# Prompt attention by units of 128 queries and two heads of either group

## The diff under test

A unit is now 128 queries and two heads of either group, four rows of scores in all, 16 units, without a loop. The query tiles come in the order 1, 3, 5, 7, 6, 4, 2, 0. The products of group 0 (partitions 0 to 63) and group 1 (64 to 127) follow each other in turn, for scores and for values. In the value products the values are stationary and 256 columns of turned probabilities moving, so that all branches add up in one bank and the output comes out turned already. The probabilities are therefore scaled before they are turned, by GpSimd, with factors from VectorE. Work is issued in groups of about two score slots of the next unit and two tiles of this one. The bias strips of all heads are loaded in the stage before and stay.

```diff
@@ -1529,6 +1529,10 @@
                     sp.wait_ge(s_tr, 2)
                 for g in range(G):
                     sp.dma_start(turned[:, g], src[:, :, kv, g, :]).then_inc(s_raw, 16)
+            for i in range(4):
+                for g in range(G):
+                    strip = bass.AP(k.biasfwd_d.tensor, (4 * g + i) * NFWD, [[1, P], [1, T]])
+                    sp.dma_start(k.strip[:, 4 * g + i, :], strip).then_inc(k.s_strip[i], 16)
...
+    units = [(ti, ip) for ti in (1, 3, 5, 7, 6, 4, 2, 0) for ip in range(2)]
+    NU = len(units)
+    SELB, CMPB, WINB = range(3)
+    GATE = (1, 0, 2)
+    COL = (0, T, T + 64)
+    SW = T + 64 + 5 * P
+    RING = 6
...
+    def tiles_of(ti):
+
         nw = min(ti + 1, 5)
+        return ([(SELB, P * m, P, m) for m in range(ti + 1)] + [(CMPB, COL[CMPB], min(8 * ti + 7, NCP), 0)]
+                + [(WINB, COL[WINB] + P * (5 - nw + m), P, ti + 1 - nw + m) for m in range(nw)])
+
+    def slots_of(ti):
+
+        n = P * (ti + 1)
+        return ([(SELB, ii, a, min(512, n - a)) for ii in range(2) for a in range(0, n, 512)] + [(None, 0, 0, 0)]
+                + [(WINB, ii, P * max(ti - 3, 0), n - P * max(ti - 3, 0)) for ii in range(2)])
...
+    groups, first = [], []
+    for u in range(-1, NU):
+        sl = list(range(slot0[u + 1], slot0[u + 2])) if u + 1 < NU else []
+        tl = list(range(tile0[u], tile0[u + 1])) if u >= 0 else []
+        first.append(len(groups))
+        for m in range(max((len(sl) + 1) // 2, (len(tl) + 1) // 2)):
+            last = 2 * m + 2 >= len(tl) and u >= 0
+            groups.append((sl[2 * m:] if last else sl[2 * m:2 * m + 2], tl[2 * m:2 * m + 2]))
+            if last:
+                break
+    first.append(len(groups))
+    NGR = len(groups)
+    by_act = [bool(groups[m][0]) for m in range(NGR) for _ in groups[m][1]]
...
+    exp_at, rr_at = [[] for _ in range(NGR)], [[] for _ in range(NGR)]
+    for u in range(NU):
+        end = first[u + 1] - 1
+        for br in range(3):
+            m = ready[u, br]
+            for r in range(4):
+                exp_at[min(m + 1 + (r // 2 if br != CMPB else 0), end)].append((u, br, r))
+            rr_at[min(m + (3 if br != CMPB else 2), end)].append((u, br))
...
+        S = k.sb("Sp", [P, 2, 4, SW], ctx=ctx)
+        PT = k.sb("PTp", [P, RING, 512], ctx=ctx)
...
+            for u, (ti, ip) in enumerate(units):
+                for br in range(3):
+                    pool.wait_ge(s_rr, 3 * u + br + 1)
+                    c, w = start_col(ti, br), width(ti, br)
+                    for r in range(4):
+                        ins = pool.tensor_scalar(S[:, u % 2, r, c:c + w], S[:, u % 2, r, c:c + w], rr[:, u % 2, br, r:r + 1], None, ALU.mult)
+                    ins.then_inc(s_scl, 1)
...
+            def scores(q):
+                u, br, ii, a, w = slots[q]
+                ti, ip = units[u]
+                t = slice(P * ti, P * ti + P)
+                if q >= 2:
+                    pe.wait_ge(s_add, q - 1)
+                if br is None:
+                    nn = min(8 * ti + 7, NCP)
+                    for ii in range(2):
+                        for g in range(G):
+                            half = slice(HD * g, HD * g + HD)
+                            if ti >= 4:
+                                pe.matmul(k.bank[2 * (q % 2) + g][:, P * ii:P * ii + P], k.qT[half, 2 * ip + ii, t],
+                                          k.kwT[half, P * (ti - 4):P * (ti - 3)], start=True, stop=True)
+                            mm = pe.matmul(k.bank[2 * (q % 2) + g][:, 256 + 64 * ii:256 + 64 * ii + nn], k.qT[half, 2 * ip + ii, t],
+                                           k.kcpT[half, 0:nn], start=True, stop=True)
+                else:
+                    key = k.ksT if br == SELB else k.kwT
+                    for g in range(G):
+                        half = slice(HD * g, HD * g + HD)
+                        mm = pe.matmul(k.bank[2 * (q % 2) + g][:, 0:w], k.qT[half, 2 * ip + ii, t], key[half, a:a + w], start=True, stop=True)
+                mm.then_inc(s_sc, 1)
+
+            def turn(n):
+                u, br, col, kk, _ = tiles[n]
+                pe.wait_ge(s_scl, 3 * u + br + 1)
...
+                for r in range(4):
+                    mm = pe.transpose(k.bank[4 + n % 3][0:kk, P * r:P * r + P], S[:, u % 2, r, col:col + kk], k.ident[:, :])
+                mm.then_inc(s_T, 1)
...
+            def values(n):
...
+                for g in range(G):
+                    if br == CMPB:
+                        v = k.vcp[0:kk, HD * g:HD * g + HD]
+                    else:
+                        at = (384 if br == SELB else 640) + HD * g
+                        v = k.kv[:, tt, at:at + HD]
+                    mm = pe.matmul(k.bank[7][HD * g:HD * g + HD, 0:256], v, PT[0:kk, n % RING, 256 * g:256 * g + 256],
+                                   start=(n == tile0[u]), stop=(n == tile0[u + 1] - 1))
...
+            for m, (sl, tl) in enumerate(groups):
+                for q in sl:
+                    scores(q)
+                for n in tl:
+                    turn(n)
+                for n in groups[m - 1][1] if m else []:
+                    values(n)
+            for n in groups[-1][1]:
+                values(n)
...
+        def evict(eng, n, sem, act):
+            u, br, _, kk, _ = tiles[n]
+            eng.wait_ge(s_T, n + 1)
+            if n >= RING:
+                eng.wait_ge(s_pv, n - RING + 1)
+            if act:
+                eng.activation(PT[0:kk, n % RING, :], k.bank[4 + n % 3][0:kk, :], ACT.Copy).then_inc(sem, 1)
+            else:
+                eng.tensor_copy(PT[0:kk, n % RING, :], k.bank[4 + n % 3][0:kk, :]).then_inc(sem, 1)
...
+            def factors(u, br):
+                ti, ip = units[u]
+                gate = k.small[:, ti, 0:24].rearrange("p (g i r) -> p g i r", g=G, r=3)[:, :, 2 * ip:2 * ip + 2, GATE[br]]
+                dve.wait_ge(s_exp, 3 * u + br + 1)
+                ch.link(dve.tensor_scalar(rr[:, u % 2, br, :], ls[:, u % 2, br, :], 1e-30, None, ALU.max))
+                ch.link(dve.reciprocal(rr[:, u % 2, br, :], rr[:, u % 2, br, :]))
+                row = rr[:, u % 2, br, :].rearrange("p (g i) -> p g i", g=G)
+                dve.tensor_tensor(row, row, gate, ALU.mult).then_inc(s_rr, 1)
...
+            for m, (sl, tl) in enumerate(groups):
+                for q in sl:
+                    sums(q)
+                for u, br in rr_at[m]:
+                    if ready[u, br] < m:
+                        factors(u, br)
+                for q in sl:
+                    u, br = slots[q][0], slots[q][1]
+                    br = CMPB if br is None else br
+                    if ready[u, br] == m and not any(x > q and slots[x][1] == br for x in sl):
+                        bounds(u, br, q)
+                for u, br in rr_at[m]:
+                    if ready[u, br] == m:
+                        factors(u, br)
+                for n in tl:
+                    if not by_act[n]:
+                        evict(dve, n, s_evd, False)
...
+            def exponentials(u, br, r):
+                ti, ip = units[u]
+                if r == 0:
+                    act.wait_ge(s_nm, 3 * u + br + 1)
+                c, w = start_col(ti, br), width(ti, br)
+                ins = act.activation(S[:, u % 2, r, c:c + w], S[:, u % 2, r, c:c + w], ACT.Exp, bias=nm[:, u % 2, br, r:r + 1],
+                                     accum_out=ls[:, u % 2, br, r:r + 1])
+                if r == 3:
+                    ins.then_inc(s_exp, 1)
+
+            def output(u):
+                ti, ip = units[u]
+                act.wait_ge(s_pv, tile0[u + 1])
+                act.activation(k.oaT[:, 2 * ip:2 * ip + 2, P * ti:P * ti + P], k.bank[7][:, 0:256].rearrange("p (i t) -> p i t", i=2),
+                               ACT.Copy).then_inc(s_o, 1)
+
+            for m, (sl, tl) in enumerate(groups):
+                for n in tl:
+                    if by_act[n]:
+                        evict(act, n, s_eva, True)
+                if tl and m in first and m > first[1]:
+                    output(tiles[tl[0]][0] - 1)
+                for u, br, r in exp_at[m]:
+                    exponentials(u, br, r)
+            output(NU - 1)
...
@@ -2677,6 +2681,8 @@
                 k.vcp = k.sb("vcp", [T // STRIDE, P], ctx=dctx)
                 nsa_project(k)
                 k.stage_done()
+                k.strip = k.sb("strip", [P, H, T], ctx=dctx)
+                k.s_strip = [k.lasting_sem(f"s_strip{i}") for i in range(4)]
```

More of the change, by code:

```diff
@@ L1597, in prompt_attention @@
     assert T // SEL <= TOPN
[L1598 to L1605, removed]
@@ L1607, in ptiles @@
-    def ptiles(ti):
-        sel = [(P * s, P) for s in range(ti + 1)]
-        nw = min(ti + 1, 5)
[L1611 to L1624, removed]
@@ L1625, in prompt_attention @@
-    NFD = len(fills) - NFA
-    def copied(upto, odd):
-        return sum(1 for f in fills[:upto] if f[3] % 2 == odd)
-    with ExitStack() as ctx:
```

(247 more changed lines are left out.)

## The computation

```python
def masked_softmax(s, mask):
    s = jnp.where(mask, s.astype(jnp.float32), NEG)
    m = jnp.max(s, axis=-1, keepdims=True)
    e = jnp.where(mask, jnp.exp(s - m), 0.0)
    return e / jnp.maximum(jnp.sum(e, axis=-1, keepdims=True), 1e-30)

def nsa_core(q, qpos, gates, kc, vc, cend, ks_blk, vs_blk, kw, vw, wpos, rel_bias):
    ...
    s_c = jnp.einsum('btghd,bngd->btghn', qg, kc) + bias_c
    p_c = masked_softmax(s_c, (dist_c >= 0)[:, None, None, :])
    o_c = jnp.einsum('btghn,bngd->btghd', p_c.astype(vc.dtype), vc)
    ...
    s_s = jnp.einsum('btghd,btgkd->btghk', qg, k_sel) + bias_s
    p_s = masked_softmax(s_s, (dist_s >= 0)[:, :, :, None, :])
    o_s = jnp.einsum('btghk,btgkd->btghd', p_s.astype(v_sel.dtype), v_sel)
    ...
    s_w = jnp.einsum('btghd,bsgd->btghs', qg, kw) + bias_w
    p_w = masked_softmax(s_w, mask_w)
    o_w = jnp.einsum('btghs,bsgd->btghd', p_w.astype(vw.dtype), vw)
    return gates[..., 0:1] * o_c + gates[..., 1:2] * o_s + gates[..., 2:3] * o_w
```

## Baseline

| | |
|---|---|
| time, median of three runs | 3674.04 us |
| profiled execution, its own time | 3669.99 us |
| span of the profiled execution | 3668.4 us |
| granted TensorE clock, mean of the span | 0.873 |
| busy over the span: TensorE, VectorE, ScalarE, GpSimd | 3050.1, 1508.2, 1134.4, 620.3 us |
| attention stage | 1559.7 to 2022 us |
| of that, GpSimd busy | 8.55 us |

### Profiler output for the unedited kernel

How to read it: one execution, slowest core, us unless ns; L and a number is a source line. 1 busy time by engine, 2 the same in 40 slices (tenths; PEclk the granted TensorE clock), 3 DMA queues, 4 the chain that set the end, 5 groups by cost and what they waited for, 6 DMA issues and landing times. The chain is left out here.

```text
span 3668.4 us, 48382 instructions
## 1 busy us (share of the span) xinstructions
PE 3050.1 (83%) x17167; PEld 2645.7 (72%) x17167; DVE 1508.2 (41%) x3336; ACT 1134.4 (31%) x2011; POOL 620.3 (17%) x983
## 2 busy tenths in 40 slices
PE   4799979998497649599999356899986799999996
PEld 3677758786395449577777123888875799999995
DVE  3456546564414640144555311111133444444446
ACT  3577757774421211143344000111112211111112
POOL 6556546650001000000000374000000000000000
PEclk9899989998798859777788655699998899999998
DMA  9778768871413233300000332411122211111111
GB/s 120 103 114 117 113 100 122 119 109 59 161 42 116 95 103 127 100 18 12 6 12 0 111 105 63 139 46 40 29 87 99 69 46 57 34 51 51 34 34 46
DMA packets 268889, 276.13 MB, mean 75 GB/s; under 512 B 51738, under 2 KB 224270, under 8 KB 268088
## 3 DMA queue, kind: packets, MB, share of 16 engines
q1 hardware_dynamic: 209470, 180.94, 18.2%
q0 software_dynamic: 43520, 67.82, 11.5%
q10 hardware_dynamic: 15738, 25.40, 3.9%
HBM read 241.17 MB, written 36.71 MB: 76 GB/s over the span
## 5 line engine op out<-in xcount | busy, mean ns | idle before, releaser
L232 POOL DMA_DIRECT2D raw<-in_cache_nsa_kv x768 | 457.0, 595 | 348.1 <-issue 307.1
L2193 PE MATMUL bank<-u2H,fwiH 128*128 128x344 f32 x1056 | 338.3, 320 | 39.2 <-DVE fwiL L2560 39.2
L405 ACT ACTIVATE cy<-bank 64x512 f32<-64x512 f32 x512 | 303.0, 592 | 116.9 <-PE bank L286 109.9
L2193 PE MATMUL bank<-u2H,fwiL 128*128 128x344 f32 x1056 | 337.9, 320 | 0.0
L2193 PE MATMUL bank<-u2L,fwiH 128*128 128x344 f32 x1056 | 337.7, 320 | 0.0
L2193 PE MATMUL bank<-cxH,cwH 128*128 128x512 f32 x768 | 324.5, 423 | 3.3 <-DVE cxL L517 3.3
L2193 PE MATMUL bank<-cxH,cwL 128*128 128x512 f32 x768 | 307.0, 400 | 0.0
L2193 PE MATMUL bank<-cxL,cwH 128*128 128x512 f32 x768 | 306.8, 399 | 0.0
L2193 PEld LDWEIGHTS bank<-u2H,fwiH 128*128 128x128 f32 x1056 | 199.5, 189 | 39.7 <-issue 39.7
L2193 PEld LDWEIGHTS bank<-u2H,fwiL 128*128 128x128 f32 x1056 | 199.2, 189 | 0.0
L2193 PEld LDWEIGHTS bank<-u2L,fwiH 128*128 128x128 f32 x1056 | 198.7, 188 | 0.0
(11 more groups left out here) (479 smaller groups left out, 6411.3 us busy)
## 6 DMA issues: line engine op xcount, KB each, us to landing
raw<-in_cache_nsa_kv POOLq DMA_DIRECT2D x768, 64.0 KB, 8.2
fwi<-in_w_ffn_in SPq DMA_DIRECT2D x44, 512.0 KB
raw<-in_cache_nsa_kv SPq DMA_DIRECT2D x256, 64.0 KB
wada<-in_w_ada ACTq DMA_DIRECT2D x8, 2048.0 KB
fwo<-in_w_ffn_out SPq DMA_DIRECT2D x22, 512.0 KB
gwg<-in_w_in SPq DMA_DIRECT2D x20, 512.0 KB
mwada<-in_w_ada SPq DMA_DIRECT2D x4, 2048.0 KB, 9.0
mwada<-in_w_ada_final SPq DMA_DIRECT2D x4, 2048.0 KB, 8.0
```

The source lines that it names most:

```text
L232: eng.dma_start(raw[8 * q:8 * q + 8, t % 2, nt], pages[bass.ds(at[n], 1), :, :, P * kv:P * kv + P] .rearrange("o n s c -> (o n) s c")).the ...
L405: ins = act.activation(y[HD * odd:HD * odd + HD, kk % 3, 0:2, g, 0:HP], k.bank[6 + odd][HD * g:HD * g + HD, :].rearrange("p (i r) -> p r i ...
L2193: mm = pe.matmul(out, a[x], b[y], start=start and n == 0, stop=stop and n == 2)
```

## Timing with the edit

The edit saved 3.3% of the run time.

The changed kernel takes 3554.72 us (median of four runs, 3542.59 to 3562.01), the kernel before 3672.18 us (four runs): 117 us less. The ratio is 0.9672 (95% interval 0.964 to 0.9705).

What follows compares the result with a forecast made beforehand. TensorE was taken to bound the attention stage: 67 + 242/1.4 = 240 us at full clock, 304 at clock 0.79, plus some 25 makes about 330 instead of 462; the rest stays, so 3542 us, range 3480 to 3615.

Steps and rivals of the forecast that it cites:

- TensorE is the bound of the stage before: Prompt attention stage before the change, 462 us: TensorE busy 428.67 us, VectorE 245.49, ScalarE 182.38.
- One after another there is no gain, 309 us against 318 us of work: TensorE's stage work at full clock without overlap: 309 us after the change, 318 us before.
- The forecast for a kernel without overlap, 3605 us: Whole changed kernel if the two groups' products do not overlap, at the old mean clock: about 3605 us.
- Overlap gains 1.4: Two groups' score and value products on separate array halves: 242 us divided by 1.4, giving 240 us with transposes.
- Mean clock 0.79: TensorE in the changed stage keeps the old mean clock of 0.79, so 240 us at full clock become 304 us.
- Boundaries and handshakes add 25 us: Unit boundaries and branch handshakes add some 25 us to TensorE's 304 us in the stage.
- GpSimd 80 to 150 us: GpSimd scales 69,800 columns in 192 operations, priced from its copy of 1,024 columns in 1.03 us: 80 to 150 us.
- A hop before every transpose: GpSimd's scaling adds a hop before every transpose in the stage; no separate size given.
- VectorE 200, ScalarE 215 us: Busy times in the changed stage, about 200 and 215 us, both expected below TensorE's.
- A stage of about 330 us, 3542 us in all: Changed attention stage about 330 us, from 462 us, the rest of the span unchanged; whole kernel 3542 us.
- The way to a slower kernel: Pairs do not overlap and extra waits keep 1.2 GHz throughout: stage 618 us, whole 3830 us; chance of slower 0.07.

## Looking back

### Why the forecast of the time held, and which of its terms did not

The main cause of the gain is that TensorE now works on both halves of its array at once. With both groups' products put on the same half, all else as changed, the kernel took 3631.28 us in place of 3554.72: 77 of the 117 us gained, and 76.8 of the 132.2 us by which the stage shrank. The traces show it directly: four instructions of 512 score columns take 1.06 us with the pairs on two halves and 1.91 us on one, and eight value instructions take 1.02 and 1.87 us. The Trainium skill, page "TensorE: Matmul & The Clock Gate", section "Part 3: Packing small matmuls — row/col tiling", says that products on different row or column groups run at the same time; the trace agrees, with a factor of 1.80 to 1.89 for two halves.

Most of the rest is the clock. Without any overlap the reorganised stage takes 408.6 us against 464.0; TensorE is busy for 44 us less and idle for 12 us less. Yet its own work is no smaller: at the prices of that kernel's trace (0.128 us for a transpose, 0.234 for a value instruction, 0.454 to 0.478 for 512 score columns) it is 76 + 139 + 124 to 130 = 339 to 345 us at full clock, against 318 before. What differs is the mean granted clock, 0.92 against 0.79: 464.0 x 0.79 = 367 us at full clock before, 408.6 x 0.92 = 376 us in that kernel. Two edits bear on this part, each measured in a kernel of its own, so that their sizes do not add up. Turning only the value products in the kernel before (64 columns of values stationary and 128 turned columns moving, in place of 128 and 64) brought its clock to 0.90, its stage down by 30.3 us and its time down by 21 us. Putting only the query tiles of the changed kernel back in ascending order cost 22 us of stage, 14 us of them idle time of TensorE and 8 us busy time at a clock of 0.86 in place of 0.88. That the loop with its four pass boundaries is gone was not tried alone.

Point by point:

- "TensorE is the bound of the stage before": right; it was busy 429 of 464 us.
- "One after another there is no gain, 309 us against 318 us of work": no gain of work is right, but the work without overlap measured 339 to 345 us. The forecast for a kernel without overlap, 3605 us, is near the 3631 measured by luck. It kept the mean clock at 0.79, where 0.92 was measured; each instruction was dearer (0.234 against 0.213 us for values, 0.454 to 0.478 against 0.427 for scores; why is not shown); and that figure leaves out the boundaries and the GpSimd hop, whose scaling alone cost 29 us of stage there.
- "Overlap gains 1.4": this step failed in size. It assumed that two instructions in a row on the same half hold each other up; measured are 1.83 for values and 1.80 to 1.89 for scores.
- "Mean clock 0.79": failed; measured 0.88. With both terms right TensorE's work is 76 + 75 + 65 to 72 = 216 to 223 us at full clock (0.128, 0.127 and 0.240 to 0.265 us apiece), about 250 us at 0.88; the trace has 266 us busy, the forecast had 304.
- "Boundaries and handshakes add 25 us": failed; the stage is 332 us and TensorE idle for 66 of them, 49 us in waits for GpSimd.
- "GpSimd 80 to 150 us": failed; 226 us. The price was taken from a copy, at 1.0 ns for a column, and the multiply costs 2.5. With the scaling cut to one column the kernel took 3519.45 us, so scaling costs 35 us of time (43 us of stage), and the sum had no term for it but a share of those 25 us. "A hop before every transpose" named the mechanism, but at too small a price.
- "VectorE 200, ScalarE 215 us": too high, 174 and 175 us; neither was the bound.
- "A stage of about 330 us, 3542 us in all": 331.8 and 3554.72 us. The stage came out right within 2 us by luck: two terms were too dear (overlap and clock: 304 us of TensorE's work forecast, 266 measured) and one too cheap by as much (25 us for boundaries and handshakes, 66 us of TensorE idle measured, most of it behind GpSimd). The time lies 13 us above the forecast, mainly because the gain was 117 us where the stage lost 132; the stages ahead, which the forecast held fixed, ended 22.8 us later in the profiled execution.
- The way to a slower kernel, pairs that do not overlap and a clock of 1.2 GHz throughout, did not come: without overlap the stage's mean clock was 0.92.

### What to carry to other kernels

Where products have 64 rows or 64 output columns, issue the two halves' products next to each other, and price the pair at little more than one of them. When a mean clock of a stage is below 1.0, ask what work precedes each rise, not only what idle precedes each fall: here the same products with 64 stationary columns and 128 moving, in place of 128 and 64, cut the stretches at 1.2 GHz around the four pass starts from 51, 48, 38 and 38 us to 20, 20, 31 and 17 us. Price an operation on GpSimd from a row of the same operation, not from a copy, and count a hop between four engines as waits of whole rows, not as signals.

### What the runs showed of the hardware

- A TensorE that is busy all the time can stay at 1.2 GHz: in the kernel before, 24.00 of 24.00 us busy at a granted clock of 0.50. The page "TensorE: Matmul & The Clock Gate" of the Trainium skill, Part 1, has it that the throttled state is the default and activity releases it; the trace agrees in part: the clock did come back while TensorE worked, but only after some 44 us of unbroken busy time in the first pass, and with the value products turned after some 14 us.
- GpSimd's fp32 multiply in place costs 2.5 ns for a column of 128 partitions, with a factor for each partition or a constant alike.
- Two products of 64 rows, or of 64 output columns, on different halves of the array run at once in fp32: four instructions of 512 columns take 1.06 us on two halves and 1.91 us on one, eight of 256 columns into 64 output columns 1.02 and 1.87 us.
- Some small VectorE operations take longer while GpSimd scales. The rows of the factors, min, median and longest in ns, of the changed kernel and then of the one with the short scaling:

```profile
L1830 DVE TENSOR_SCALAR rr<-ls x48: 166/171/730, 1587.6 to 1905.3; 128x4 f32<-128x4 f32 x48
L1831 DVE RECIPROCAL rr<-rr x48: 177/178/180, 1587.8 to 1905.5; 128x4 f32<-128x4 f32 x48
L1833 DVE TENSOR_TENSOR rr<-rr,small x48: 161/166/624, 1588.0 to 1905.8; 128x4 f32<-128x4 f32 x48
```

```profile
L1829 DVE TENSOR_SCALAR rr<-ls x48: 161/170/171, 1584.6 to 1861.2; 128x4 f32<-128x4 f32 x48
L1830 DVE RECIPROCAL rr<-rr x48: 177/178/180, 1584.8 to 1861.4; 128x4 f32<-128x4 f32 x48
L1832 DVE TENSOR_TENSOR rr<-rr,small x48: 161/165/166, 1585.0 to 1861.6; 128x4 f32<-128x4 f32 x48
```

The scalar operation and the one with two inputs reach 730 and 624 ns, the reciprocal does not move. The Trainium skill, page "SBUF — State Buffer", section "Who interferes with whom", says that GpSimd and certain VectorE operations, those with two inputs in SBUF and those like tensor_scalar in a two-port mode, take one port pair in turn; these rows agree as to which operations are touched. Most of them are not: the medians stay at 171 and 166 ns. In sum it is small: VectorE is busy 174 us with the scaling and 160 us without.
